# Late modulation dots moved behind the attention, and GpSimd on the last pair of output tiles

## What was changed

Behind the last attention tile VectorE does two dots in place of four; of the two left over, one more runs in the loop behind the sample states (three in place of two) and one behind the second merge tile, and the four `gate2_half` of the merge move one tile down. GpSimd starts the three `g2k` gate tiles behind ring tile 21 in place of 19. In the second layer norm VectorE centers and scales three pairs of output tiles in place of four, and GpSimd takes the last pair; the tiles 6 and 7 then wait for GpSimd. Ring tile 0 also waits for a semaphore. Unused semaphores are dropped.

```diff
@@ gpsimd: ada_load
-                if q in (1, 3):
-                    pool.wait_ge(S["shd_used"], (KT - 1, KT)[q // 2])
+                if q in (0, 1, 3):
+                    pool.wait_ge(S["shd_used"], (KT - 2, KT - 1, KT, KT)[q])
@@ gpsimd: the loop over ring tiles
-                if q == 19:
+                if q == 21:
                     pool.wait_ge(S["ml_ops"], 1)
                     pool.wait_ge(S["gs_rdy"], KT)
                     for n in range(3):
@@ gpsimd: end
+            pair, wide = res[:, KT - 2:KT, HALO:NO], [P, 2, NO - HALO]
+            pool.wait_ge(S["ln_cc"], 2)
+            nc.gpsimd.tensor_tensor(pair, pair, lnc[:, HALO:NO].unsqueeze(1).to_broadcast(wide), ALU.subtract)
+            pool.wait_ge(S["ln_r"], 2)
+            pool.drain()
+            nc.gpsimd.tensor_tensor(pair, pair, lnr[:, HALO:NO].unsqueeze(1).to_broadcast(wide), ALU.mult).then_inc(S["ln_g"], 1)
@@ scalar: last affine operations
-                a.wait_ge(S["ln_t"], KT // 2 + k // 2 + 1)
+                if k < 6:
+                    a.wait_ge(S["ln_t"], KT // 2 + k // 2 + 1)
+                else:
+                    a.wait_ge(S["ln_g"], 1)
@@ vector: attention loop
                 if u == KT + 1:
-                    for _ in range(4):
+                    for _ in range(2):
                         ada_half()
@@ vector: behind the sample states
-            while count["half"] < 2 * N_ADA:
+            while count["half"] < 2 * N_ADA - 1:
                 ada_half()
             gate2_half(0, 0)
             gate2_half(0, 1)
@@ vector: merge
-                if 1 <= m < 5:
-                    gate2_half((m + 1) // 2, (m + 1) % 2)
+                if m == 1:
+                    ada_half()
+                if 2 <= m < 6:
+                    gate2_half(m // 2, m % 2)
@@ vector: ln_vec
-                V.reciprocal(lnr[:, c], lnr[:, c])
-                for k in range(0, KT, 2):
+                V.reciprocal(lnr[:, c], lnr[:, c]).then_inc(S["ln_r"], 1)
+                for k in range(0, KT - 2 * ln, 2):
                     drain()
                     V.tensor_tensor(res[:, k:k + 2, c], res[:, k:k + 2, c], lnr[:, c].unsqueeze(1).to_broadcast([P, 2, w]), ALU.mult)\
                      .then_inc(S["ln_t"], 1)
-                    if k + 2 < KT:
+                    if k + 2 < KT - 2 * ln:
                         center(k + 2)
@@ vector: end
             for k in (5, 7):
+                if k == 7:
+                    dve.wait_ge(S["ln_g"], 1)
```

More of the change, by code:

```diff
@@ L298, in build @@
         names = ("small_in wg_in const_in mask_in late_in dg_rdy sb_rdy sb_cp shd_used shm_rdy hb_rdy gshift_rdy shb_rdy ck_part ck_cp ck_rdy kc_rdy ada_used pan_used asm_rdy at_rdy c2_in sel_in c2_sig scp_rdy one_rdy mod_rdy hh_rdy h0_rdy h_rdy hs_rdy hl_rdy wkh_in wkl_rdy kt_step gate_part gate_cp gate_rdy gate_free kt_rdy kt_free ko_rdy ko_cp "
-                 "own_rdy row_a row_d prep_rdy prep_cols prep_r prep_g turn_rdy turn_cp wd_add wd_exp kw_rdy em_exp nb_rdy nb_cp g_rdy gs_rdy u_rdy cp_rdy cq_rdy "
-                 "ml_ops gt_rdy sg_rdy vt_tr vt_cp s_rdy s_used mx_rdy ex_rdy pn_rdy tr_rdy pt_rdy pv_rdy o_used "
-                 "ms_rdy mp_rdy nu_rdy nm_rdy ns_rdy e_done c_done var_rdy sd_rdy hn_rdy ht_rdy ht_cp yb_rdy mg_rdy r_rdy sq_rdy acc_rdy st_rdy ln_mc ln_cc ln_v ln_s ln_t h2_rdy h2s_rdy h2t_rdy "
+                 "own_rdy row_a row_d prep_rdy prep_cols prep_g turn_rdy turn_cp wd_add wd_exp kw_rdy nb_rdy nb_cp g_rdy gs_rdy u_rdy cp_rdy cq_rdy "
+                 "ml_ops sg_rdy vt_tr vt_cp s_rdy s_used mx_rdy ex_rdy pn_rdy tr_rdy pt_rdy pv_rdy o_used "
+                 "ms_rdy mp_rdy nu_rdy nm_rdy ns_rdy e_done c_done var_rdy sd_rdy hn_rdy ht_rdy ht_cp yb_rdy mg_rdy r_rdy sq_rdy acc_rdy st_rdy ln_mc ln_cc ln_v ln_s ln_t ln_r ln_g h2_rdy h2s_rdy h2t_rdy "
                  "cv_rdy gl_rdy act_rdy cs_done cs_out y_rdy yo_rdy cn_rdy cn_done shift_rdy kwh_rdy kwl_rdy xh_rdy xl_rdy wh_rdy wl_rdy gsh_rdy gsl_rdy out_done ring_used res_in der_rdy").split()
```

## The computation

```python
mod = silu(c) @ w_ada + b_ada
sh1, sc1, g1, sh2, sc2, g2 = split(mod, 6)
h = x * (1 + sc1) + sh1
z = h @ w_in          # q, k, v of A and B, gates
ya = local_attention(qa, ka, va, sinks)               # windowed, 16 heads
hm, C, n, m = mlstm_chunkwise(qm, km, vm, i, f, ...)  # 4 heads, matrix memory
yb = sigmoid(og) * head_norm(hm, mlstm_norm_w)
merged = sigmoid(ga) * (ya @ w_proj_a) + sigmoid(gb) * (yb @ w_proj_b)
x = layer_norm(ALPHA * x + g1 * (merged @ w_out), ln1_w, ln1_b)
h = x * (1 + sc2) + sh2
f, conv_new = conv_ffn(h, conv_buf, w_up, b_up, conv_w, conv_b, w_down)
x = layer_norm(ALPHA * x + g2 * f, ln2_w, ln2_b)
```

## Where the time went without the edit

| what | value |
|---|---|
| time, median of 3 runs | 460.42 us (460.13 to 460.99) |
| the profiled execution's own time | 459.47 us |
| its span on the slowest core (core 6) | 457.6 us |
| spans of cores 0 to 7 | 451.8, 457.4, 455.1, 452.7, 456.3, 452.3, 457.6, 449.0 us |
| TensorE busy, core 6 | 436.7 us (95%) |
| VectorE / ScalarE / GpSimd busy | 334.5 / 164.1 / 43.1 us |
| granted TensorE clock, 252 to 256 us: cores 0 to 5 | 0.57, 0.94, 1.00, 0.57, 1.00, 0.61 |
| granted TensorE clock, 256 to 260 us: cores 0 to 5 | 1.00, 0.50, 1.00, 1.00, 0.60, 0.96 |
| core 2, TensorE waiting behind the last attention tile | 1.7 us (copy of the attention) + 1.7 us (first mLSTM weights) |
| DMA share between 248 and 252 us, cores 0 to 5 | 0.94 to 1.05, 311 to 342 GB/s |

### Profiler output for the unedited kernel

How to read it: one execution, slowest core, us unless ns; L and a number is a source line. 1 busy time by engine, 2 the same in 40 slices (tenths; PEclk the granted TensorE clock), 3 DMA queues, 4 the chain that set the end, 5 groups by cost and what they waited for, 6 DMA issues and landing times.

```text
span 457.6 us, 8787 instructions; the slowest of 8 cores (449.0 to 457.6 us)
## 1 busy us (share of the span) xinstructions
PE 436.7 (95%) x3280; PEld 390.6 (85%) x3280; DVE 334.5 (73%) x804; ACT 164.1 (36%) x424; POOL 43.1 (9%) x153
## 2 busy tenths in 40 slices
PE   8999999999999999999999699999899999999991
PEld 6667758988997878998887489999799999999991
DVE  5577878889787867887885768865887777776515
ACT  3456666333665454143442131102432222230003
POOL 0000010000000100000011000000322222230000
PEclk9999999999999999999999599999999999999997
DMA  7999999565796585796679466998288988788811
GB/s 195 305 319 338 323 341 312 184 199 184 244 300 221 203 273 193 261 320 242 231 217 335 186 236 194 304 329 297 106 285 266 342 298 291 279 279 289 307 54 48
DMA packets 26054, 115.87 MB, mean 253 GB/s; under 512 B 3270, under 2 KB 7032, under 8 KB 17308
## 3 DMA queue, kind: packets, MB, share of 16 engines
q1 hardware_dynamic: 20484, 96.83, 63.3%
q0 software_dynamic: 4656, 16.87, 10.8%
q10 hardware_dynamic: 872, 1.62, 1.0%
HBM read 113.11 MB, written 2.20 MB: 252 GB/s over the span
## 4 chain that ended last, share of the span: by engine, by line
PE 80%; DMA 10%; DVE 5%; ACT 2%; DVEq 1%; issue 1%; SPq 0%; ACTq 0%
PE ps L501 54%; DMA ada_panel<-in_w_ada 5%; DMA ada_ring<-in_w_adaT 3%; PE ps L599 2%; PE ps L683 2%; PE ps L684 2%; DMA w_ring<-in_w_v 2%; PE ps L685 2%; PE ps L532 1%; PE ps L553 1%; PE ps L709 1%; PE ps L554 1%; PE ps L738 1%; PE ps L526 1%; PE ps L513 1%
## 5 line engine op out<-in xcount | busy, mean ns | idle before, releaser
L501 PE MATMUL ps<-x_then_h,w_ring 128*128 128x136 f32 (+2 forms) x736 | 100.8, 294 | 0.0
L501 PEld LDWEIGHTS ps<-x_then_h,w_ring 128*128 128x128 f32 x736 | 93.1, 191 | 7.1 <-issue 4.0
L501 PE MATMUL ps<-h,w_ring 128*128 128x136 f32 x672 | 78.1, 279 | 0.3 <-ACT u_rows L1207 0.3
L501 PEld LDWEIGHTS ps<-h,w_ring 128*128 128x128 f32 x672 | 77.9, 190 | 0.5 <-ACT u_rows L1207 0.5
L1315 DVE CUSTOM_DVE_ANT_0 ada_prod<-ada_ring,silu_bc 128x1024 f32<-128x1024 f32 x48 | 58.6, 1220 | 10.8 <-DMA ada_ring<-in_w_adaT 8.4
L501 PE MATMUL ps<-ffn_act,w_ring 128*128 128x134 f32 x352 | 40.5, 277 | 0.0
L501 PEld LDWEIGHTS ps<-ffn_act,w_ring 128*128 128x128 f32 x352 | 40.4, 189 | 0.0
L1207 ACT ACTIVATE u_rows<-ps,ffn_consts 128x136 f32<-128x136 f32 x44 | 16.3, 374 | 59.1 <-PE ps L501 57.2
L424 POOL DMA_DIRECT2D ada_ring<-in_w_adaT x24 | 12.8, 536 | 225.3 <-DVEq L1319 164.6
L1182 ACT ACTIVATE squares<-residual 128x136 f32<-128x136 f32 (+1 forms) x16 | 5.1, 316 | 62.5 <-DVEq L1659 62.5
L553 PE MATMUL ps<-w_key_hi,h_hi 128*128 128x512 f32 x56 | 23.8, 425 | 0.2 <-ACT h_hi L925 0.2
(11 more groups left out here) (371 smaller groups left out, 781.6 us busy)
## 6 DMA issues: line engine op xcount, KB each, us to landing
w_ring<-in_w_own SPq DMA_DIRECT2D x68, 1024.0 KB, 6.2
ada_ring<-in_w_adaT POOLq DMA_DIRECT2D x24, 512.0 KB, 7.7
ada_panel<-in_w_ada SPq DMA_DIRECT2D x8, 512.0 KB, 10.6
w_ring<-in_w_v SPq DMA_DIRECT2D x8, 512.0 KB, 7.9
x_then_h<-in_x SPq DMA_DIRECT2D x7, 528.0 KB, 12.5
w_ring<-in_x_tok SPq DMA_DIRECT2D x8, 448.0 KB, 6.5
shift_k<-in_w_adaT SPq DMA_DIRECT2D x4, 512.0 KB, 13.6
ada_panel<-in_w_adaT SPq DMA_DIRECT2D x4, 512.0 KB, 13.5
```

Source lines behind the costliest of these rows:

```text
L501: last = mm(out, ring[:, s % NS, col:col + P], x, start=(k == 0), stop=(k == kts - 1))
```

## Measured

Run time went down by 0.68%.

The changed kernel took 458.40 us (median of 9 executions, lowest 457.08), the kernel before 460.77 us (460.13 to 462.9): a ratio of 0.9932, 95% interval 0.9912 to 0.9953, or 3.1 us faster (0.0068 x 460.77). The forecast was 454.5 us, and 458.4 lies above its range.

What follows compares the result with a forecast made beforehand. TensorE's own stream was taken to bound the kernel nearly everywhere; -3.4 to -8.3, +0.8 and -0.7 us gave about -6 us for the slowest core: 454.5 us, range 451.8 to 457.5.

Steps and rivals of the forecast that it cites:

- The hole: Behind the last attention tile: two dots fewer save about 5 us of TensorE waiting, and about 3 us more by clock.
- The earlier tile: Weight tile the fifth dot behind the last attention tile idles 5.39 us for: lands earlier, three gate tiles no longer ahead.
- The slowest core: Gain of the slowest core limited to about 6 us, as core 2, waiting only 3.4 us, may be last afterwards.
- The merge: One more dot (about 1.35 us) ahead of the mLSTM outputs: TensorE loses 0.6 to 0.9 us, summed as +0.8.
- the fifth dot: Inside the merge of the mLSTM outputs: the fifth dot should fit, no loss counted.
- The end: Second layer norm: VectorE drops one of four subtract-and-multiply rounds (about 0.86 us each), GpSimd done in time; worth 0.7 us.

## Afterwards

### Why the prediction was right in the direction and wrong in the size

**The hole, right.** The forecast said that TensorE's waits behind the last attention tile come from a VectorE dot that waits for its tile with the attention copy behind it, and that two dots fewer close the hole and keep the clock up: 8.3 us on the slowest core, 3.4 us on core 2. From the last attention values to the mixed part of the mLSTM, core 6 took 25.8 us before and 17.5 after, core 2 20.9 and 17.5. This is the main cause of the measured gain: 17.5 us on all eight cores in place of 19.5 to 25.8. Of the 8.3 us on core 6, 4.6 are waits of TensorE (3.78 + 1.13 before, 0.28 after), and 3.7 are matmuls that the lower clock had made longer; the forecast had 5 and 3. With the dots moved alone, the four cores at full clock took 17.5 to 18.9 us; with GpSimd's end alone the hole stayed (20.8 to 24.2 us). On core 1 of before the clock was granted at 0.50 for 256 to 260 us, behind the hole, that is at 1.2 in place of 2.4 GHz; after, it is 1.00 on that core from 230 to 380 us.

**The earlier tile, right, but it needs the dots.** With the gate tiles loaded later and all dots left in place, the wait moved to another tile inside the fourth mLSTM head (4.7 us on core 1, with the clock at 0.51 behind it). The two parts close the hole together.

**The slowest core, near in size, by luck.** The forecast took about 6 us net for the slowest core, because core 2, whose hole was worth only 3.4 us, might be last afterwards. That order did not hold: core 2 ended at 453.4 us, and the slowest core after was core 7, whose hole had been the smallest (2.0 us over the floor of 17.5; the mean of the cores was 4.5). It reached the last attention values 4.6 us later than in the execution before (248.9 against 244.3 us), about where the latest core had been then (248.7), and in the seven executions that the ratio counts its span lay anywhere from 451.8 to 456.6 us. The size was near all the same. With the 3.9 us that the merge and the end gave back, a time 3.1 us shorter means some 7 us won by the slowest core, and the spans of the two profiled executions (457.6 and 456.6 us) mean some 5; both are estimates, with the mean of the cores for what was given back. The forecast's hole of 6.1 (6 + 0.8 - 0.7) lies between. What the forecast missed are the two terms that follow: the merge at 1.9 in place of 0.8 us and the end at +2.0 in place of -0.7, together 3.8 of the 3.9 us between 454.5 and 458.4.

**The merge, mis-sized.** The forecast gave 0.6 to 0.9 us for one more dot ahead of the mLSTM outputs and nothing for the fifth dot inside the merge. Measured: 1.9 us (34.45 to 36.36 from the transposes to the first layer norm's sums), and as much with the dots moved alone. Read from the starts of the matmuls of core 7, each tile of 16 against 1.85 us: about 1.3 us lie ahead of and in the first tile of the projection of these outputs (the wait of 0.84 us, and then outputs that come one by one, 0.28 us each, 2.25 / 8, for matmuls that want one each 0.23), and about 0.6 us at the starts of its last two tiles and of the next projection, which need banks that the merge has read. The first two of these, 0.25 us, come ahead of the fifth dot, as VectorE is behind without it: it reads the third tile 6.5 us behind the start of the projection, where on the same core before it was 5.9. Only the last 0.36 us stand behind the fifth dot. So the step that the fifth dot fits failed by some 0.36 us, and the rest of the miss goes with the late start of the outputs.

**The end, wrong in sign.** The forecast was -0.7 us, as VectorE drops one round of 0.86 us. Measured: +2.0 us in the mean of the cores. The step that failed is that work handed to GpSimd is work saved on VectorE. Two VectorE operations took longer beside GpSimd's, by 0.45 us (0.68 against 0.23) and 0.39 us (0.83 against 0.44), together 0.84 us, so VectorE ended no earlier (6.64 against 6.63 us behind the start of the last statistics matmul). With GpSimd's part alone they took as long (0.68 and 0.85 us), and with the old end put back into the changed kernel 0.23 and 0.44. Both stretched operations end within 0.1 to 0.3 us behind GpSimd's, though they began while it ran. The Trainium skill, page "SBUF — State Buffer", section "Who interferes with whom", says that VectorE and GpSimd share one pair of ports that one instruction holds to its end, with the other engine blocked until then; the trace agrees, with 0.68 us for an operation of 0.23. The +2.0 us itself, which the forecast had no term for, lies in the output transfers: on the slowest core the last two ran at 63 to 123 GB/s in place of 200 to 318, and they landed late. With GpSimd's end alone the end took 10.5 to 10.7 us, and with the whole change but the old end 11.6 to 12.1, so this part is not GpSimd's. With the gate tiles moved alone it took 10.1 to 10.7 us, and with the dots moved alone 10.3 to 10.4 on three of four cores (11.7 on the fourth). So, of the kernels run, the long end stands on all cores at full clock only in the two that have both the dots and the gate tiles moved. That cores which end close together collide there was argued and not shown; the cause stays open.

The sum for the mean of the cores is then -4.5 + 1.9 + 2.0 + 0.1 (ahead of the hole) = -0.5 us, which is the difference of the mean spans of the two profiled executions (454.0 and 453.5). The time of the slowest core gained more, 3.1 us; in the execution before, the longest holes (23.0 to 25.8 us) were those of the three latest cores.

### What to carry to other kernels

A wait for a load in program order costs what stands behind it: when the engine that others wait for has filler work, put the filler whose data may be late behind the operations that release the others, and count where it goes, since an engine with less to spare than a dot takes (about 1.35 us here, from one start to the next) passes the rest on to the next consumer. Two engines do not add up where one stands still while the other works: before a pair of operations is handed to GpSimd, look in a trace for a VectorE operation of the same kind beside a GpSimd one and compare its duration with its usual one. With several cores, forecast the mean of the cores and the spread apart, because a gain on the slowest core of one execution ends at the next slowest, and another core may be the slowest in the next.

### What was unexpected of the hardware

The output transfers of 134 KB have the same sizes in all kernels and yet ran at very different rates: the 536-byte packets of the last two, by the transfer records, took 28 ns each on every core before and, in the mean of a transfer, 53 to 96 ns in at least one of the last two on six of the eight cores after. On cores 1 and 5, the first to end, they stayed at 28 ns. From the last data to its landing it took 0.9 to 2.1 us before and 2.0 to 2.9 us after, on cores 1 and 5 too. The Trainium skill, page "DMA: Bandwidth & Descriptors", section "Latency and other measured facts", says that the access to HBM takes longer at high load and makes up most of a transfer's fixed cost. No run here measured the load, so it is not shown that the later landings come from it.
